# A blockwise triangular inversion on compact 32-wide blocks, and the order of the work around it

## The chip, the cores and the metric

The kernel runs as one program on the 8 cores of one Trainium2 chip. Cores 0 to 3 are one die, cores 4 to 7 the other. Its time is the device time of the slowest core, in microseconds (us). PE is TensorE, DVE is VectorE, ACT is ScalarE; each works through its own list of instructions in the order written, and semaphores make one wait for another. PSUM has 8 banks of 128 partitions by 512 fp32 values; all operands here are fp32, and a fp32 matmul leaves two records in the trace (32 matmuls are x64).

## The reference

One layer of a hybrid decoder: three token-mixing branches, merged by gates, then a convolutional feed-forward part. The change lies in the second branch, RWKV-7, with 8 heads of width 64 over 1024 prompt tokens (and 2 groups of 4 decode tokens per core):

```python
kk = kk / jnp.maximum(jnp.sqrt(jnp.sum(kk * kk, axis=-1, keepdims=True)), 1e-12)
k = hd(k * (1.0 + (a - 1.0) * k_a))
seq = (r, decay, k, v, -kk, kk * a)
def step(s, inp):
    r_t, w_t, k_t, v_t, a_t, b_t = inp
    sa = jnp.einsum('nhvk,nhk->nhv', s, a_t)
    s = (s * w_t[:, :, None, :] + sa[..., None] * b_t[:, :, None, :]
         + v_t[..., None] * k_t[:, :, None, :])
    return s, jnp.einsum('nhvk,nhk->nhv', s, r_t)
y = group_norm(y) * ln_w + ln_b
y = (y + bonus) * g                     # bonus from r, k, v; g from a low-rank gate
```

## The kernel before

The recurrence is not stepped token by token. The 1024 tokens are cut into 16 chunks of 64, and inside a chunk the effect of the `sa` term is a triangular system. So for each chunk and head a unit lower triangular 64x64 matrix must be inverted. Two heads (a pair) are worked on together: 32 matrices, one pair of heads after another, four pairs j = 0 to 3. A *unit* is one of 16 slots of a tile of 128 partitions, with two matrices in its partition halves 0-63 and 64-127.

**The inversion.** `LA` holds the strictly triangular parts, `X` the inverse so far and `XT` its transpose, each 128 x 16 x 64. It doubles the size of the inverted diagonal blocks per level: 1 to 2, 4, 8, 16, 32, 64. Level 0 needs no product (`first_level`, DVE). Levels 1 to 4 do, for each half s of the units (8 units, 16 matrices), the product `yy` = LA times X (PE, 16 matmuls of a 64x64 weight by 64 columns, banks 0 and 1), a copy of it to `Yc` (ACT), the product `zt` = Yc times XT (PE, banks 2 and 3), a masked copy into XT and a 32x32-block transposition of XT into X (DVE: `copy_predicated`, `transpose`). Level 5 joins the two 32-blocks with 32x32 matmuls (`unit32`). Then `XT` is the weight of the products `ux`.

**What stands around it.** While PE inverts pair j, it also makes the inputs of pair j+1: `beside(j, part)` puts a piece of that work (`prep`) into the list by hand. `k0` to `k2`, `v0` to `v2` and `r` are projections of the hidden state (8 matmuls of depth 128 each; "k1", 0, 4 is the first half of k1), `decay`, `rate` and `norm` three matmuls each whose results ACT or DVE take out of banks 6, 7 and 5. DVE has its own `beside`: `decay` (a scan over all tokens and a subtraction), `rate`, `norm` (three reads of banks 6, 7, 5, line 2096), `kp`, `r`, `a`, `b`; ACT has `exps`, `root`, `square`. For j = 3 there is no next pair and `beside` issues the merge gates instead: 24 tiles of 8 matmuls by 134 columns, in banks 5 and 6 in turn, each read by ACT (`save_gate`, line 1580).

**Banks.** `take(b)` makes PE wait until the last reader of bank b is done, `give` says who that is. `prep_bank(j, 5)` is bank 5 for j > 0.

**After the inversion** of pair j come the products of the chunk window, and then 15 steps over the chunks (c = 1 to 15) in which PE and DVE take turns: a matmul, then a scaled copy (`carry`, line 2301), with projections of the next pairs between. The first of them waits for `Gm` (a masked sum over 128x1024, DVE). At the end of pair j: the group norm (`mm(hones, SQ)` into bank 3, read by DVE on line 2361), the first products of pair j+1 (`LA`, banks 0 and 1, and then `KA`, banks 2 and 3), the output gate (bank 1), and `rw_done` once DVE has written the pair's output. `turned` transposes four tiles on PE with the identity; ACT moves each to its place, and from the third on waits for `rw_done` of the pair before.

The group norm's end and the next pair's start, on PE:

```python
if j < 3:
    first_products(j + 1)
pe.wait_ge(sem("gn_fn"), 2 * j + 1)
take(3)
mm(pb[3][:, 0:WN], hones[:], SQ).then_inc(sem("post_done"), 1)
```

Of the kernel before, what the change touches and what calls it, by code (L numbers as in the profile page):

```python
# [107 lines left out]
def trunk(nc, I, O):  # L108
# [5 lines left out]
    with ctx:  # L114
# [33 lines left out]
        low = sb("low", [P, 4, 2])  # L148
        AR = 28000
# [106 lines left out]
        LA, XT, Kt, Vt, X, Bt, Yc = (carve(9652 + o, UN, RCH) for o in (0, 3072, 4096, 5120, 6144, 8192, 9216))  # L256
        Y5 = Yc[:, 0:UN // 2, :].rearrange("p a t -> p (a t)").rearrange("p (u t) -> p u t", t=32)
# [3 lines left out]
        Gm, Sb = Kt, Yc  # L261
# [150 lines left out]

        def units(h):
            return slice(NC // 2 * h, NC // 2 * (h + 1))
# [11 lines left out]
        def prep_bank(j, b):  # L426

            return b if j else 6 if b == 7 else 7

# [210 lines left out]
        def _(pe):  # L640
# [326 lines left out]
            def prep(j, part, lo, hi):  # L967
# [18 lines left out]
                elif part == "r":  # L986
                    project(j, r, prep_bank(j, 5), slice(O0 - 1, O0 + NO), "zr_ev", lo, hi)
# [71 lines left out]

            def first_products(j):  # L1060
# [8 lines left out]
            for j in range(4):  # L1069
# [20 lines left out]
                def yy(l, s):  # L1090
# [4 lines left out]
                    for c, u, q in in_half(s):  # L1095
                        m = mm(by_unit(s)[q, u % 8, :], LA[q, u, :], X[q, u, :])
# [3 lines left out]
                def zt(l, s):  # L1100
# [3 lines left out]
                    for c, u, q in in_half(s):  # L1104
                        m = mm(by_unit(2 + s)[q, u % 8, :], Yc[q, u, :], XT[q, u, :])
# [23 lines left out]

                yy(1, 0)  # L1130
# [3 lines left out]
                beside(j, "decay")  # L1134
# [3 lines left out]
                after_level = {2: [("norm", 0, KT)], 3: [("r", 0, 4)], 4: [("r", 4, 8), ("v0", 0, 1)]}  # L1138
                for l in range(2, LAST):
# [3 lines left out]
                    for fill in after_level[l]:  # L1143
                        beside(j, *fill)

                lo_, hi_ = (lambda q: slice(q.start, q.start + 32)), (lambda q: slice(q.start + 32, q.stop))
                every_unit = [(u, q) for u in range(UN) for q in (half_of(0), half_of(1))]
                for s in range(2):
                    pe.wait_ge(sem("x_ev"), inverse_at(j, LAST - 1, s))
                take(0)  # L1150
                for u, q in every_unit:
                    m = mm(unit32(0)[hi_(q), u, :], LA[lo_(q), u, 32:64], X[lo_(q), u, 0:32])
                m.then_inc(sem("yy_done"), 1)
                give("yy_ev", 0)
                beside(j, "v0", 1, 3)
                pe.wait_ge(sem("yy_ev"), level_at(j, LAST, 0))
                take(2)
                for u, q in every_unit:
                    m = mm(unit32(2)[lo_(q), u, :], Y5[hi_(q), u, :], XT[hi_(q), u, 32:64])
                m.then_inc(sem("zt_done"), 1)  # L1160
                give("zt_ev", 2)
                beside(j, "v0", 3, 7)
# [269 lines left out]
        def _(act):  # L1432
# [164 lines left out]
            def prep(j, part):  # L1597
# [36 lines left out]
                elif part == "r":  # L1634
                    act.wait_ge(sem("proj_done"), base + G + 1)
                    b = prep_bank(j, 5)
# [57 lines left out]
            def inverse_starts(j):  # L1694
# [5 lines left out]
                copy(XT, idS[:, :].unsqueeze(1).to_broadcast([P, UN, RCH])).then_inc(sem("x_unit"), 1)  # L1700

            def products_out(j):

                act.wait_ge(sem("la_done"), j + 1)
                for s in range(2):
                    copy(LA[:, units(s), :], by_unit(s)).then_inc(sem("la_ev"), 1)
# [3 lines left out]
            for j in range(4):  # L1710
# [22 lines left out]
                beside(j, "k2")  # L1733
                for l in range(1, LAST):
                    for s in range(2):
                        act.wait_ge(sem("yy_done"), level_at(j, l, s))
                        copy(Yc[:, units(s), :], by_unit(s)).then_inc(sem("yy_ev"), 1)
# [3 lines left out]
                    beside(j, *{1: ("decay", "square"), 2: ("rate",), 3: ("exps", "norm"), 4: ("root", "r")}[l])  # L1741
                act.wait_ge(sem("yy_done"), level_at(j, LAST, 0))
                copy(Y5, unit32(0)).then_inc(sem("yy_ev"), 1)
                beside(j, "v0")
# [84 lines left out]
        def _(dve):  # L1829
# [247 lines left out]
            def prep(j, part):  # L2077
# [6 lines left out]
                elif part == "decay":  # L2084

                    dve.wait_ge(sem("lora_ev"), 2 * G * j + G)
                    step(v.tensor_tensor_scan(CW, resets[:], WS, 0.0, MUL, ADD))
                    step(tt(WS, CW, WS, SUB), "prep_sums")
                elif part == "rate":
                    dve.wait_ge(sem("lora_ev"), 2 * G * (j + 1))  # L2090
                    step(v.tensor_scalar(TMP, AS, 1.0, par("rw_k_a", j), SUB, MUL))
                    step(stt(Kc, TMP, 1.0, Kc, ADD, MUL))
# [48 lines left out]
            first_pair = {0: "rate", 1: "norm", 4: "r", 5: "a"}  # L2141
# [16 lines left out]
            def levels(t):  # L2158
# [6 lines left out]
                for l in range(LEVELS):  # L2165
# [16 lines left out]
                    elif t == 1 and l in first_pair:  # L2182
                        prep(0, first_pair[l])
# [33 lines left out]
            for t in range(2):  # L2217
# [18 lines left out]
                if t == 0:  # L2236
                    prep(0, "decay")
                    zero_tail(0, 0, 1, 4)
# [6 lines left out]
            eight = lambda m: m.unsqueeze(1).to_broadcast([P, UN // 2, RCH])  # L2245
            in_row = lambda x, s: x[:, units(s), :].rearrange("p u t -> p (u t)")

            def other_way(s):

                step(v.transpose(in_row(X, s), in_row(XT, s)), "x_ev")  # L2250

            def first_level(j):

                dve.wait_ge(sem("x_unit"), j + 1)
                for s in range(2):
                    dve.wait_ge(sem("la_ev"), 2 * j + s + 1)
                    step(v.copy_predicated(XT[:, units(s), :], eight(m_lt[:, 0, :].bitcast(words)), LA[:, units(s), :]))
                    other_way(s)

            first_level(0)  # L2260
# [7 lines left out]
            for j in range(4):  # L2268
# [13 lines left out]
                dve.wait_ge(sem("zt_done"), level_at(j, LAST, 0))  # L2282
                step(v.copy_predicated(XT[:, :, 32:64], m_lt[:, LAST, 32:64].bitcast(words).unsqueeze(1).to_broadcast([P, UN, 32]),
# [233 lines left out]
```

## Time and profile before

| | us |
|---|---|
| median of 3 runs (lowest, highest) | 903.78 (899.24, 906.78) |
| the profiled execution | 897.85 |
| span of its slowest core, core 1 | 896.0 |
| spans of the other cores | 880.1 to 894.5 |
| PE, DVE, ACT busy on core 1 | 797.5, 478.9, 247.9 |
| stretch of pairs 0 to 2 on core 1 (one pair) | 95 each |

All rows and times of the trace below are of core 1 and count from its span's start. The four pairs run from about 328 to 708 us: the inversion of pair 0 begins at 345, of pair 1 at 441, of pair 2 at 537, of pair 3 at 634. Before lie the weights' first loads and the other two branches, behind them the merge and the feed-forward part.

### The profile page before, as it was taken

What the parts mean: (1) busy time and instruction counts of PE and PEld (TensorE: products, weight loads), DVE (VectorE), ACT (ScalarE), POOL (GpSimd) and SP (SyncE); (2) the same over time, 40 slices, a digit from 0 to 9 for tenths busy, and PEclk for the clock granted to TensorE, in tenths of its full rate; (3) what the DMA queues carried; (4) which work ended last, traced back from release to release, by engine and by line L of the source; (5) the groups of instructions that cost most, each with busy time, mean ns of one, the idle gap of its engine ahead of it and who ended that gap; (6) DMA issues with size and microseconds to landing.
All of it is one profiled execution on the core that took longest, in us unless ns stands there. A gap on an engine that the chain in (4) does not pass through costs nothing.

```text
span 896.0 us, 21934 instructions; the slowest of 8 cores (880.1 to 896.0 us)
## 1 busy us (share of the span) xinstructions
PE 797.5 (89%) x9588; PEld 612.9 (68%) x9588; DVE 478.9 (53%) x1098; ACT 247.9 (28%) x530; POOL 75.3 (8%) x217
## 2 busy tenths in 40 slices
PE   4698799989899689799989988997999797999996
PEld 3255566665455457665777567756998796999995
DVE  0448999954167854664675458466134235333335
ACT  3331102040232325401541046203411201322223
POOL 7004970000000000000000000000000000000000
PEclk9789788888779879899999999898999998899998
DMA  8951104032452550002000200002624399899900
GB/s 258 309 171 38 57 0 107 1 101 72 153 188 101 188 148 1 2 3 71 7 2 3 95 7 2 2 23 82 226 105 143 96 285 298 264 286 295 301 19 29
DMA packets 69551, 101.67 MB, mean 113 GB/s; under 512 B 2896, under 2 KB 41424, under 8 KB 69456
## 3 DMA queue, kind: packets, MB, share of 16 engines
q1 hardware_dynamic: 67008, 96.88, 33.8%
q10 hardware_dynamic: 2448, 3.39, 1.3%
q8 instruction: 76, 1.25, 0.6%
q14 instruction: 19, 0.16, 0.1%
HBM read 98.99 MB, written 1.27 MB: 112 GB/s over the span
## 4 chain that ended last, share of the span: by engine, by line
PE 71%; DVE 15%; DMA 7%; ACT 3%; issue 2%; SPq 1%; DVEq 0%; ACTq 0%
PE ps L658 69%; DMA W<-in_w_ada 7%; DVE arena L1843 3%; PE ps L662 2%; DVE arena L2250 1%; DVE mixer L1843 1%; DVE arena L1846 1%; DVE arena L2279 1%; DVE xo L1846 1%; DMA W<-in_w_in 1%; DVE Y L1843 1%; DVE Y L1846 1%; ACT arena L1442 1%; DVE Y L2096 1%; DVE hT L1843 1%
## 5 line engine op out<-in xcount | busy, mean ns | idle before, releaser
L658 PE MATMUL ps<-hT,W 128*128 128x134 f32 (+2 forms) x1520 | 361.7, 389 | 16.3 <-DVE Y L2096 11.6
L658 PEld LDWEIGHTS ps<-hT,W 128*128 128x128 f32 x1520 | 239.4, 201 | 89.4 <-DVE Y L2096 12.0
L658 PEld LDWEIGHTS ps<-arena 64*64 64x64 f32 (+3 forms) x6088 | 181.2, 137 | 93.8 <-issue 57.4
L658 PE MATMUL ps<-arena 64*64 64x64 f32 (+6 forms) x6088 | 217.7, 231 | 26.2 <-DVE arena L2361 5.9
L1442 ACT ACTIVATE arena<-ps 128x512 f32<-128x512 f32 (+9 forms) x188 | 85.4, 480 | 259.3 <-PE ps L658 247.4
L658 PE MATMUL ps<-hT,arena 128*128 128x134 f32 x896 | 108.0, 283 | 4.6 <-DVE hT L2401 4.6
L658 PEld LDWEIGHTS ps<-hT,arena 128*128 128x128 f32 x896 | 106.7, 195 | 5.2 <-issue 4.2
L1846 DVE SCALAR_TENSOR_TENSOR arena<-arena,PAR 128x134 f32<-128x134 f32 x88 | 31.5, 358 | 77.0 <-ACT arena L1810 74.6
L1843 DVE TENSOR_TENSOR arena<-arena 128x200 f32<-128x200 f32 (+13 forms) x84 | 43.2, 514 | 41.1 <-PE ps L658 37.7
L633 POOL COPY arena<-arena 128x4 f32<-128x4 f32 x22 | 4.1, 187 | 597.1 <-DMA arena<-in_conv_state 597.1
L2279 DVE COPY_PREDICATED arena<-mixer,ps 128x512 f32<-128x512 uint32 x32 | 23.5, 733 | 45.2 <-PE ps L658 44.6
L658 PE MATMUL ps<-W,arena 128*32 128x512 f32 x192 | 33.6, 833 | 12.5 <-DMA W<-in_w_ada 12.5
L2301 DVE TENSOR_SCALAR arena<-ps,arena 128x64 f32<-128x64 f32 x64 | 18.1, 284 | 36.0 <-PE ps L658 35.0
L1843 DVE TENSOR_TENSOR hT<-arena 128x134 f32<-128x134 f32 (+1 forms) x38 | 18.8, 496 | 31.2 <-ACT arena L1487 29.6
L1526 ACT ACTIVATE arena<-ps 128x344 f32<-128x344 f32 x18 | 8.2, 457 | 79.0 <-PE ps L658 79.0
L2250 DVE STREAM_TRANSPOSE arena<-arena 128x512 f32<-128x512 f32 x40 | 28.5, 712 | 1.4
L662 PE MATMUL ps<-ident,arena 128*128 128x128 f32 x144 | 20.3, 288 | 9.2 <-DVE flag L1976 8.9
L662 PEld LDWEIGHTS ps<-ident,arena 128*128 128x128 f32 x144 | 18.0, 150 | 12.8 <-DVE flag L1976 9.1
L658 PE MATMUL ps<-arena,ones 128*128 128x344 f32 x48 | 16.1, 501 | 11.9 <-ACT arena L1479 11.9
L1533 ACT ACTIVATE arena<-ps 128x344 f32<-128x344 f32 (+1 forms) x12 | 5.5, 456 | 75.8 <-PE ps L658 75.8
L658 PEld LDWEIGHTS ps<-W,arena 128*32 128x32 f32 x192 | 6.0, 129 | 25.8 <-DMA W<-in_w_ada 14.0
L1843 DVE TENSOR_TENSOR arena<-arena,mixer 128x64 f32<-128x64 f32 (+3 forms) x42 | 19.7, 468 | 4.9 <-ACT arena L1442 3.6
(238 smaller groups left out, 666.3 us busy)
## 6 DMA issues: line engine op xcount, KB each, us to landing
W<-in_w_ada SPq DMA_DIRECT2D x12, 2048.0 KB, 10.2
W<-in_w_in SPq DMA_DIRECT2D x8, 2048.0 KB, 9.3
arena<-in_w_up SPq DMA_DIRECT2D x16, 1024.0 KB, 9.4
arena<-in_w_down SPq DMA_DIRECT2D x8, 1024.0 KB, 7.2
W<-in_w_in SPq DMA_DIRECT2D x13, 512.0 KB, 7.7
W<-in_w_up SPq DMA_DIRECT2D x6, 1024.0 KB, 9.6
arena<-in_w_out SPq DMA_DIRECT2D x2, 2048.0 KB, 12.9
W<-in_w_down SPq DMA_DIRECT2D x3, 1024.0 KB, 6.8
```

The lines of the kernel that those rows point to most:

```text
L633: pool.tensor_copy(u[:, :, NQ:NQ + 2], cvs[:, :, p, :]).then_inc(sem("u_in"), 1)
L658: return nc.tensor.matmul(out, lhsT, rhs, start=start, stop=stop, skip_group_check=True)
L662: return nc.tensor.transpose(out, in_, ident[0:n, 0:n])
L1442: return nc.scalar.activation(out, in_, ACT.Copy)
L1526: yield nc.scalar.activation(dst[:, gcol(g)], bank[:, 0:GW], fn)
L1533: yield nc.scalar.activation(prompt[:, g * GW:g * GW + n], bank[:, 0:n], fn)
L1843: return v.tensor_tensor(out, a, b, op)
L1846: return v.scalar_tensor_tensor(out=out, in0=a, scalar=s, in1=b, op0=op0, op1=op1)
L2096: step(v.tensor_scalar(Zn[:, gcol(g)], pb[prep_bank(j, (6, 7, 5)[g])][:, 0:GW], 1e-24, None, MAX), "sums_ev")
L2250: step(v.transpose(in_row(X, s), in_row(XT, s)), "x_ev")
L2279: step(v.copy_predicated(XT[:, units(s), :], eight(m_lt[:, l, :].bitcast(words)), by_unit(2 + s)), "zt_ev")
L2301: step(v.tensor_scalar(Sb[:, c, :], pb[2 + c % 2][:, col64(c // 2)], PC[:, c:c + 1], None, MUL), "s_ready")
```

## The change

X and XT are kept compact up to level 4 (`X32`, `XT32`: 128 x 16 x 32, a matrix's two 32x32 diagonal blocks one under the other in its 64 partitions). For the 64x64 matmuls the weight must then be block-diagonal: ACT's copies of LA and of each `yy` become two instructions per half that scale one 32-column half by 1 and the other by 0 in the partitions where it must vanish (`in_blocks`, to `LAd` and `Yd`); LA's lower left block goes to `LAo`. Ahead of level 5 ACT spreads XT32 into the full XT in two instructions.

The rest is order. `r` is projected into bank 4 instead of 5 for j > 0. `mm(hones, SQ)` follows the LA products directly, and k1's first half comes behind it; on DVE its reading (line 2361) comes ahead of `first_level`. The output gate of pair j < 3 moves behind the KA products of the next pair. `decay` on PE moves ahead of `yy` of level 1, and ACT reads it ahead of that too. On DVE, `a` moves ahead of the copy `UX`, the subtraction of `decay` and the second half of `rate` become parts of their own (`before`, `faster`) one level later, and `kp` comes after level 4.

```diff
-        LA, XT, Kt, Vt, X, Bt, Yc = (carve(9652 + o, UN, RCH) for o in (0, 3072, 4096, 5120, 6144, 8192, 9216))
+        XT, Kt, Vt, Bt, Sb = (carve(9652 + o, UN, RCH) for o in (3072, 4096, 5120, 8192, 9216))
+        X32, XT32 = (carve(9652 + o, UN, 32) for o in (6144, 6656))
+        LAd, LAo = carve(9652, UN, RCH), carve(11700, UN, 32)
+        Yd = carve(16820, UN, RCH)
...
+        def r_bank(j):
+            return 4 if j else prep_bank(0, 5)
...
-                products(j, 1, 0, "la_done", "la_ev")
-                if j in (1, 2):
-                    beside(j, "k1", 0, 4)
+                products(j, 1, 0, "la_done", "la_ev lo_ev")
+
+            def output_gate(j):
+                take(1)
+                mm(pb[1][:, 0:WN], Lw[:, P * j:P * (j + 1)], Lx[:, WIN]).then_inc(sem("post_done"), 1)
+                give("post_ev", 1)
...
-                        m = mm(by_unit(s)[q, u % 8, :], LA[q, u, :], X[q, u, :])
+                        m = mm(eight32(s)[q, u % 8, :], LAd[q, u, :], X32[q, u, :])
...
-                        m = mm(by_unit(2 + s)[q, u % 8, :], Yc[q, u, :], XT[q, u, :])
+                        m = mm(eight32(2 + s)[q, u % 8, :], Yd[q, u, :], XT32[q, u, :])
...
                 products(j, 2, 2, "ka_done", "ka_ev")
+                if j:
+                    output_gate(j - 1)
...
+                beside(j, "decay")
                 yy(1, 0)
                 yy(1, 1)
                 first_values(0)
                 first_values(1)
-                beside(j, "decay")
...
-                after_level = {2: [("norm", 0, KT)], 3: [("r", 0, 4)], 4: [("r", 4, 8), ("v0", 0, 1)]}
+                after_level = {2: ("norm", 0, KT), 3: ("r", 0, 4), 4: ("r", 4, 7)}
...
+                beside(j, "r", 7, 8)
+                beside(j, "v0", 0, 2)
                 pe.wait_ge(sem("yy_ev"), level_at(j, LAST, 0))
...
                 mm(pb[3][:, 0:WN], hones[:], SQ).then_inc(sem("post_done"), 1)
                 give("post_ev", 3)
-                take(1)
-                mm(pb[1][:, 0:WN], Lw[:, P * j:P * (j + 1)], Lx[:, WIN]).then_inc(sem("post_done"), 1)
-                give("post_ev", 1)
+                if j < 2:
+                    beside(j + 1, "k1", 0, 4)
+                if j == 3:
+                    output_gate(j)
...
+            def in_blocks(dst, src, s):
+                wide_ = src.shape[2] == RCH
+                nc.scalar.activation(dst[:, units(s), LO], src[:, :, LO], ACT.Identity, scale=m_lt[:, LAST, 32:33])
+                return nc.scalar.activation(dst[:, units(s), HI], src[:, :, HI if wide_ else LO], ACT.Identity, scale=m_hi[:, 0:1])
...
-                        copy(Yc[:, units(s), :], by_unit(s)).then_inc(sem("yy_ev"), 1)
+                        in_blocks(Yd, eight32(s), s).then_inc(sem("yy_ev"), 1)
...
+                nc.scalar.activation(XT[:, :, LO], XT32, ACT.Identity, scale=m_lt[:, LAST, 32:33]).then_inc(sem("xt_placed"), 1)
+                nc.scalar.activation(XT[:, :, HI], XT32, ACT.Identity, scale=m_hi[:, 0:1]).then_inc(sem("xt_placed"), 1)
+                beside(j, "r", "v0")
...
-                after_level = {1: ("decay",), 2: ("rate",), 3: ("norm", "kp"), 4: ()}
+                after_level = {1: ("decay",), 2: ("before", "rate"), 3: ("faster", "norm"), 4: ("kp",)}
...
-                        step(v.copy_predicated(XT[:, units(s), :], eight(m_lt[:, l, :].bitcast(words)), by_unit(2 + s)), "zt_ev")
+                        step(v.copy_predicated(XT32[:, units(s), :], eight32_of(m32[:, l, :].bitcast(words)), eight32(2 + s)), "zt_ev")
...
-                beside(j, "r")
+                beside(j, "r", "a")
                 dve.wait_ge(sem("ux_done"), 2 * j + 2)
...
-                if j < 3:
-                    first_level(j + 1)
                 dve.wait_ge(sem("post_done"), 3 * j + 2)
                 step(v.tensor_scalar(PV, pb[3][:, 0:WN], 1.0 / 64, GN_EPS, MUL, ADD), "post_ev")
                 told("gn_ready")
+                if j < 3:
+                    first_level(j + 1)
```

PE between pair 0 and pair 1, before. `64x64 x32` are the LA and then the KA products, `hT,W` k1's two halves, `arena,mixer 128x200` the sum of squares, `arena 128x200` the output gate, `ident` the first transpositions:

```order
L658 MATMUL ps<-arena 64x64 x32
L658 MATMUL ps<-hT,W 128x344 x4
L658 MATMUL ps<-arena,mixer 128x200
L658 MATMUL ps<-arena 128x200
L658 MATMUL ps<-arena 64x64 x32
L658 MATMUL ps<-hT,W 128x344 x4
L662 MATMUL ps<-ident,arena 128x128 x8
```

The same place now:

```order
L669 MATMUL ps<-arena 64x64 x32
L669 MATMUL ps<-arena,mixer 128x200
L669 MATMUL ps<-hT,W 128x344 x4
L669 MATMUL ps<-arena 64x64 x32
L669 MATMUL ps<-arena 128x200
L669 MATMUL ps<-hT,W 128x344 x4
L673 MATMUL ps<-ident,arena 128x128 x8
```

The sum of squares has moved ahead of k1's first half, the output gate behind KA.

ACT around `exps` in pair 0, before: the two copies of `yy` of level 3, then `exps` (a table load and five functions), the two copies of level 4, then `root`:

```order
L1442 ACTIVATE arena<-ps 128x512 x2
L1626 ACT_TABLE_LOAD
L1628 ACTIVATE arena<-arena 128x200
L1629 ACTIVATE arena<-arena 128x16
L1630 ACTIVATE arena<-arena 128x2
L1632 ACTIVATE arena<-arena 128x1032
L1633 ACTIVATE Y<-Y 128x1032
L1442 ACTIVATE arena<-ps 128x512 x2
L1641 ACTIVATE Y<-Y 128x1032
```

The same place now, from the last copy of level 3 on:

```order
L1730 ACTIVATE arena<-ps,mixer 128x8x32
L1731 ACTIVATE arena<-ps,m_hi 128x8x32
L1648 ACT_TABLE_LOAD
L1650 ACTIVATE arena<-arena 128x200
L1651 ACTIVATE arena<-arena 128x16
L1652 ACTIVATE arena<-arena 128x2
L1654 ACTIVATE arena<-arena 128x1032
L1655 ACTIVATE Y<-Y 128x1032
L1730 ACTIVATE arena<-ps,mixer 128x8x32
L1731 ACTIVATE arena<-ps,m_hi 128x8x32
```

Each copy has become two halves; `exps` stands where it stood, between the copies of levels 3 and 4.

DVE behind level 5 of pair 0, before: the end of `r`, then the copy `UX` (128x1024), a memset and the window's masks (64 partitions), then `a` (three rows `1846`) and `b`:

```order
L1846 SCALAR_TENSOR_TENSOR Y<-Y,PAR 128x200
L2287 COPY arena<-ps 128x1024
L2289 MEMSET arena 128x128
L1843 TENSOR_TENSOR arena<-ps,mixer 64x2x64 x2
L1843 TENSOR_TENSOR arena<-ps,mixer 64x256 x2
L1846 SCALAR_TENSOR_TENSOR Y<-Y 128x1032
L1846 SCALAR_TENSOR_TENSOR arena<-Y 128x1024
```

The same place now:

```order
L1883 SCALAR_TENSOR_TENSOR Y<-Y,PAR 128x200
L1883 SCALAR_TENSOR_TENSOR Y<-Y 128x1032
L1883 SCALAR_TENSOR_TENSOR arena<-Y 128x1024
L1883 SCALAR_TENSOR_TENSOR arena<-Y 128x8
L2335 COPY arena<-ps 128x1024
L2337 MEMSET arena 128x128
L1880 TENSOR_TENSOR arena<-ps,mixer 64x2x64 x2
```

`a` has moved ahead of the copy.

## Rows read from the trace of the kernel before

**Rows 1.** Page: the chain that ended last, by engine; the 64x64 matmuls' group.

```profile
PE 71%; DVE 15%; DMA 7%; ACT 3%; issue 2%; SPq 1%; DVEq 0%; ACTq 0%
...
L658 PE MATMUL ps<-arena 64*64 64x64 f32 (+6 forms) x6088 | 217.7, 231 | 26.2 <-DVE arena L2361 5.9
```

**Rows 2.** PE's waits, 328 to 712 us: us in total, times, longest.

```profile
PE ps L658 <- DVE Y L2096: 11.6, 3, 3.9
PE ps L658 <- DVE arena L2361: 5.9, 3, 2.5
```

**Rows 3.** PE's timeline, pair 1: start, us, instruction [idle before <-releaser].

```profile
424.82 2.58 PE L658 MATMUL ps<-hT,W 128*128 128x344 f32 x8
...
429.78 1.16 PE L658 MATMUL ps<-arena 64*64 64x64 f32 x64 [1.70 <-DVE arena L2361]
...
465.20 1.19 PE L658 MATMUL ps<-hT,W 128*128 128x135 f32 x8 [3.87 <-DVE Y L2096]
...
471.75 1.77 PE L658 MATMUL ps<-hT,W 128*128 128x135 f32 x10
474.10 1.20 PE L658 MATMUL ps<-arena 32*32 32x32 f32 x64 [0.59 <-DVE arena L2250]
...
496.35 0.33 PE L658 MATMUL ps<-arena 64*64 64x64 f32 x4 [1.04 <-DVE arena L1843]
```

**Rows 4.** Two microseconds of pair 1: busy by engine, granted clock, DMA.

```profile
468.00:470.00 2.00, 2.00 (x44) 2.00 (x42) 0.00 (x0) 0.67 (x2) 0.00 (x0) 0.52 0.00 0
```

**Rows 5.** PE's timeline, r and level 4 of pairs 0 and 2.

```profile
369.42 2.17 PE L658 MATMUL ps<-hT,W 128*128 128x135 f32 x8 [3.88 <-DVE Y L2096]
...
376.66 1.77 PE L658 MATMUL ps<-hT,W 128*128 128x135 f32 x10
...
560.40 2.17 PE L658 MATMUL ps<-hT,W 128*128 128x135 f32 x8 [3.87 <-DVE Y L2096]
...
567.71 1.77 PE L658 MATMUL ps<-hT,W 128*128 128x135 f32 x10
```

**Rows 6.** PE's timeline in three short stretches, each of one shape.

```profile
447.33 1.08 PE L658 MATMUL ps<-arena 64*64 64x64 f32 x29
...
502.33 0.55 PE L658 MATMUL ps<-arena 64*64 64x4 f32 x14
...
50.83 1.26 PE L658 MATMUL ps<-sel,arena 128*128 128x3 f32 x10
```

**Rows 7.** ACT's timeline, pair 1.

```profile
442.71 0.60 ACT L1442 ACTIVATE arena<-ps 128x512 f32<-128x512 f32 x1 [0.57 <-PE ps L658]
...
460.12 1.28 ACT L1626 ACT_TABLE_LOAD   x1
...
462.03 1.06 ACT L1632 ACTIVATE arena<-arena 128x1032 f32<-128x1032 f32 x1
463.00 1.05 ACT L1633 ACTIVATE Y<-Y 128x1032 f32<-128x1032 f32 x1
```

**Rows 8.** All engines' timeline, start of pair 3.

```profile
618.08 1.99 PE L658 MATMUL ps<-arena 64*64 64x64 f32 x64 [2.52 <-DVE arena L2361]
...
622.79 0.28 ACT L1580 ACTIVATE Y<-ps 128x134 f32<-128x134 f32 x1 [2.58 <-DVE flag L2075]
```

**Rows 9.** DVE's timeline, pair 1.

```profile
448.59 0.74 DVE L2279 COPY_PREDICATED arena<-mixer,ps 128x512 f32<-128x512 uint32 x1 [1.62 <-PE ps L658]
449.37 0.71 DVE L2250 STREAM_TRANSPOSE arena<-arena 128x512 f32<-128x512 f32 x1
...
463.53 1.62 DVE L2096 TENSOR_SCALAR Y<-ps 128x344 f32<-128x344 f32 x3
...
484.98 1.22 DVE L2287 COPY arena<-ps 128x1024 f32<-128x1024 f32 x1 [3.06 <-PE ps L658]
...
489.08 1.23 DVE L1846 SCALAR_TENSOR_TENSOR Y<-Y 128x1032 f32<-128x1032 f32 x1
490.35 1.43 DVE L1846 SCALAR_TENSOR_TENSOR arena<-Y 128x1024 f32<-128x1024 f32 x2
...
503.49 0.42 DVE L1843 TENSOR_TENSOR arena<-ps,arena 128x256 f32<-128x256 f32 x1
```

More of the change, by code:

```diff
@@ L260, in trunk @@
         WX, PQ = carve(21840, UN, P), carve(23888, WN)
-        Gm, Sb = Kt, Yc
+        Gm = Kt
         RL = carve(9652, 2, 2, 2, RCH)
@@ L1705, in products_out @@
                 for s in range(2):
-                    copy(LA[:, units(s), :], by_unit(s)).then_inc(sem("la_ev"), 1)
+                    in_blocks(LAd, by_unit(s), s).then_inc(sem("la_ev"), 1)
+                for s in range(2):
+                    copy(LAo[:, units(s), :], by_unit(s)[:, :, HI]).then_inc(sem("lo_ev"), 1)
             inverse_starts(0)
@@ L1732, in _ @@
                 turned_out(8, Vt, 1)
-                beside(j, "k2")
+                beside(j, "k2", "decay")
                 for l in range(1, LAST):
@@ L1740, in _ @@
                         first_values(1)
-                    beside(j, *{1: ("decay", "square"), 2: ("rate",), 3: ("exps", "norm"), 4: ("root", "r")}[l])
+                    beside(j, *{1: ("square", "rate"), 2: ("norm",), 3: ("exps",), 4: ("root",)}[l])
                 act.wait_ge(sem("yy_done"), level_at(j, LAST, 0))
-                copy(Y5, unit32(0)).then_inc(sem("yy_ev"), 1)
-                beside(j, "v0")
+                copy(Y32, unit32(0)).then_inc(sem("yy_ev"), 1)
+                for s in range(2):
+                    act.wait_ge(sem("zt_ev"), level_at(j, LAST - 1, s))
+                nc.scalar.activation(XT[:, :, LO], XT32, ACT.Identity, scale=m_lt[:, LAST, 32:33]).then_inc(sem("xt_placed"), 1)
+                nc.scalar.activation(XT[:, :, HI], XT32, ACT.Identity, scale=m_hi[:, 0:1]).then_inc(sem("xt_placed"), 1)
+                beside(j, "r", "v0")
                 act.wait_ge(sem("ux_done"), 2 * j + 1)
@@ L2087, in prep @@
                     step(v.tensor_tensor_scan(CW, resets[:], WS, 0.0, MUL, ADD))
+                elif part == "before":
                     step(tt(WS, CW, WS, SUB), "prep_sums")
@@ L2091, in prep @@
                     step(v.tensor_scalar(TMP, AS, 1.0, par("rw_k_a", j), SUB, MUL))
+                elif part == "faster":
                     step(stt(Kc, TMP, 1.0, Kc, ADD, MUL))
@@ L2139, in zero_tail @@
                     step(v.memset(sets[s][i][:, WCH if i == 4 else NC, :], 0.0))
-            first_pair = {0: "rate", 1: "norm", 4: "r", 5: "a"}
+            first_pair = {0: ("rate", "faster"), 1: ("norm",), 4: ("r",), 5: ("a",)}
             over = lambda m, n: m.bitcast(words).unsqueeze(1).to_broadcast([P, n, RCH])
@@ L2182, in levels @@
                     elif t == 1 and l in first_pair:
-                        prep(0, first_pair[l])
+                        for part in first_pair[l]:
+                            prep(0, part)
             def carried(t):
@@ L2237, in _ @@
                     prep(0, "decay")
+                    prep(0, "before")
                     zero_tail(0, 0, 1, 4)
@@ L2256, in first_level @@
                     dve.wait_ge(sem("la_ev"), 2 * j + s + 1)
-                    step(v.copy_predicated(XT[:, units(s), :], eight(m_lt[:, 0, :].bitcast(words)), LA[:, units(s), :]))
+                    for half in (slice(0, 32), slice(32, 64)):
+                        step(v.copy_predicated(XT32[:, units(s), :], eight32_of(m_lt[:, 0, half].bitcast(words)),
+                                               LAd[:, units(s), half]))
                     other_way(s)
+            step(tt(m32[:], m_lt[:, 0:LAST, 0:32], m_lt[:, 0:LAST, 32:64], ADD))
+            step(v.tensor_scalar(m_hi[:], m_lt[:, LAST, 32:33], -1.0, 1.0, MUL, ADD))
+            step(tt(i32[:], idS[:, 0:32], idS[:, 32:64], ADD), "m32_made")
             first_level(0)
```

33 lines of the change are left out of this document (20 added, 13 removed).

## The prediction

> **What bounds the kernel now.** The page's chain comes first: of the work that ended last 71% is PE and 15% DVE, and the 64x64 matmuls are its largest group of instructions, 6,088 records of 231 ns each, most of which overlap [rows 1]. So between 328 and 708 us time is won in two ways: less PE work, or less waiting of PE. PE's waits in that stretch, summed by releaser, show where it stands still [rows 2]. The first line, 11.6 us in three times, is DVE's reading of the norm's sums (L2096); the second, 5.9 us in three times, the reading of the sum of squares (L2361). PE's timeline puts them in place [rows 3]. After level 3, r's first half wants bank 5 and waits 3.87 us. At the pair's start KA wants bank 3 and waits 1.70. Two small ones follow: 0.59 ahead of level 5, 1.04 ahead of the first step over the chunks. Each pair repeats them.
>
> The last view is the granted clock, and it adds a cost that no wait shows. At 468 to 470 us, behind the long wait, it is 0.52: PE is at the lower of its two levels (1.2 GHz) though it works without a gap [rows 4].
>
> **The change part by part.** All terms are made against the profiled execution, 897.85 us; the median of the three runs is 5.9 above it, and the sums are moved by that at the end. A pair has one wait of a kind, and pair 3 has merge gates in place of the next pair's work, so "three times" means the inversions of pairs 0 to 2.
>
> *r in bank 4.* Its readers finished at the end of the pair before, so r waits for nobody: the 11.6 us [rows 2] go. What is late next stands below (exps).
>
> *The clock behind it.* From r's start to the start of its second half lie 6.55 us in pair 1 [rows 3], 7.24 and 7.31 in pairs 0 and 2 [rows 5]. At the full clock this work would take 5.0: 29 records of 64x64 take 1.08 and four take 0.33, so one more costs 30 ns and the 128 records of level 4 some 3.9 [rows 6]; r's eight records have a 128-wide weight, which costs 112 ns each ((1.26-0.25)/9, a tail of a quarter microsecond taken off), with their tail 1.1. The difference is 1.55 + 2.24 + 2.31 = 6.1 us, gone with the wait if nothing as long takes its place.
>
> *Exps uncovered.* ACT runs exps (a table load and five functions, 460.12 to 464.05, 3.93 us [rows 7]) between the copies of level 3 and level 4. Today the wait on bank 5 covers it. Then `zt` of level 4 waits for ACT's copy of `yy`, which is queued behind exps. A copy is now two halves of 256: 0.60 for 512 [rows 7] and 0.28 for 134 [rows 8] give 0.38 each by a straight line, less 0.09 by which two neighbours overlap (1.06 long, begun 0.97 apart [rows 7]), so 0.67. From the last issue of `yy` (level 3, second half) ACT needs a matmul's tail of 0.2 (0.33 - 4 x 0.03 [rows 6]) and then 0.2 + 0.67 + 3.93 + 0.67 = 5.5. PE has two `zt`, r's first half and two `yy`: 4 x 0.87 + 1.1 + 0.15 = 4.7, the 0.15 for hand-overs. PE waits 0.8, three times: -2.4. Bounds: nothing (halves of 0.3, exps without gaps) to 2 us each (halves of 0.6 and hand-overs of 0.4).
>
> *Compact products.* A product stays 32 records with 64-wide weights; only the moving columns fall from 64 to 32. No such shape is in the trace. The nearest rows: 14 records of 64 by 4 columns take 0.55 us, so even 4 columns cost (0.55-0.20)/13 = 27 ns where 64 cost 30 [rows 6]. The weight sets the pace, so 32 columns cost 27 to 28: a product of 32 falls from 0.97 to 0.87, 64 products make **6.4 us**. The other bound is half, as if the columns set the pace: 64 records with 32-wide weight and 32 columns take 1.20 [rows 3], 16 ns each after the tail, so 0.51 a product and 29 us in all. I take the first, since there the weight is the same.
>
> The Trainium skill, "TensorE: Matmul & The Clock Gate", section "LDWEIGHTS (loading the stationary operand)", makes a weight load last by its columns alone, over 1.2 ns: 53 ns for 64 columns. With two heads side by side in the array that would be 27 per record, an estimate that agrees with the row of 4 columns; by it this term is 7.7. The rule speaks against the purpose of compact columns.
>
> *DVE's and ACT's copies.* A masked copy and transposition of a half take 0.74 + 0.71 today [rows 9]; on 256 elements 0.42 each (the last of [rows 9]). That frees DVE by 0.6 per half, but inside a level PE goes on with the other half meanwhile, so I count it where PE waits: ahead of level 5, 0.59 becomes 0.2, three times: 1.2 us. The copies of `LAo` and the spreading into XT (1.1 us of ACT behind level 5's first product) I cost at nothing: v0 and the second product cover them. Without that cover the spreading would cost 1.1 a pair.
>
> *KA at the pair's start.* The sum of squares is read ahead of `first_level` (two halves of 0.74 + 0.71 [rows 9], 2.9 us), so KA's 1.70 goes, in pairs 1 and 2: 3.4. PE then reaches the third transposition sooner, and ACT's copy of that waits for `rw_done`, which moves ahead by about 1.4 of the 1.7 (the transposition's 0.71 and copies still stand ahead of it on DVE; an estimate); 0.3 comes back twice: 2.8 us. In pair 3 KA waits 2.52 and then runs at the lower clock, 1.99 instead of 1.16 [rows 8]. That wait goes too, but the third gate tile needs bank 5, which ACT empties for the first only after a flag of DVE, at 622.79 [rows 8]; `first_level` stays ahead of that flag, which comes only about 1 us sooner. So PE stops there, some 4 us: 0 to 1.7 won, I take 0.7.
>
> *a ahead of UX.* Before the copy `UX` DVE is idle 3.06; `a` takes 1.23 + 1.43 = 2.7 [rows 9] and fits. `Gm` then comes 2.7 sooner than now and its wait of 1.04 goes [rows 3], three times: 3.1. The price, if `a` started late by more than 0.4: UX late by that.
>
> *Costed at nothing:* the output gate behind KA (its 0.3 us of PE only moves), decay a product earlier, `before`, `faster` and `kp` a level later (DVE's readers of these come after level 5). DMA: all weight loads hang on the pairs' progress and shift with them.
>
> Sum: 11.6 + 6.1 - 2.4 + 6.4 + 1.2 + 2.8 + 0.7 + 3.1 = 29.5. 897.85 - 29.5 = 868.4 in the profiled execution's terms, **874** as a median.
>
> **The rivals.**
>
> *Columns set the pace.* Then products fall by 0.46 instead of 0.10: 23 us more. But PE then comes sooner to each hand-over of a level: 12 of them lose about 0.5 (6), and exps is uncovered by 4 x 0.36 = 1.4 more, three times (4.3). Net 12.7: 862. For it speaks the row of 32x32; against it 4 columns at 27 ns.
>
> *The wait only moves.* If ACT's exps ended 3 us later than worked out (its inputs come from DVE's scan and the subtraction, which now lies a level later), PE would wait 3 to 4 us ahead of `zt` of level 4, with the lower clock behind. Terms one to three (15.3) would be nothing, 14 us are left: 890. The trace of before speaks against it: exps had its input when its table was loaded.
>
> *The change doesn't do what it says:* bank 4 is still being read when r comes. Terms one and two go, and exps is covered as now: 14 us are left, 890 too.
>
> *Slower.* The copies are now twice as many instructions in a row on ACT. If a half took as long as a whole, a level's hand-over would leave PE idle each time by more than about 1.7 us (that long a wait left the clock up at KA, 1.16 [rows 3]; 2.52 did not [rows 8]), and levels 2 to 4 would run at the lower clock: 12 products of 0.87, the norm's 1.9 (six records of 344 columns; eight take 2.58 [rows 3]) and r's 1.1 are 13.5 us that double, four times 54, less the 29.5: about 24 slower, 928. For it speaks that four instructions instead of two lie between `yy` and `zt`; against it 0.28 for 134 elements.
>
> **How the numbers follow.** Forecast 0.64, columns 0.14, wait moved 0.14, not done 0.03, slower 0.05. The forecast's own range is 864 to 884: exps from 0 to 2 us each (+2.4, -3.6), the clock's 6.1 half gone, gates 0.7 down or 1 up, the level-5 wait, and products up to 12 us on the other side. The columns' 862 and half of the moved wait belong inside: 859 to 890. About 1% is what a measurement of this kernel can tell from no change: under 894.7 is faster. Moved wait and not-done lie near that edge; I give 0.90 to faster, 0.05 to same, 0.05 to slower.
>
> **What would show it.** In pairs 0 to 2 r has no idle time before it and the clock stays full there; ahead of `zt` of level 4 stands a short wait on ACT's copy, under 2 us; a run of 64x32 records shows 27 to 28 ns each (near 16, the columns did it); KA unwaited in pairs 1 and 2; in pair 3 a new wait of PE on ACT's gate copy, about 4 us; the first chunk step without its 1.04. A pair's period would be some 86 instead of 95. Most wrong would I be if exps or the halves on ACT were longer than worked out: then a wait of over 2 us stands in the levels and the clock's row falls again.

## The result and the profile after

| | before | changed |
|---|---|---|
| median, us (lowest to highest, 21 runs each) | 903.78 (897.65 to 973.96) | 893.44 (884.43 to 905.89) |
| ratio, 95% interval | | 0.9889 (0.9862 to 0.9916) |
| spans of the cores in the profile, us | 880.1 to 896.0 | 875.5 to 894.4 |
| core 1's span, us | 896.0 | 883.9 |

The change makes the kernel some 10 us faster, a third of the 29.5 forecast, and outside the range. The ratio is taken from fast runs alone, as in some runs of any kernel the cores of a die have a lower clock and the time is some per cent longer.

First the page of the changed kernel, taken on its slowest core, core 5: the chain by engine, and the group that answers to [rows 1].

```profile
PE 73%; DVE 12%; DMA 8%; ACT 5%; issue 2%; SPq 1%; DVEq 0%; ACTq 0%
...
L669 PE MATMUL ps<-arena 64*64 64x64 f32 (+7 forms) x6088 | 217.1, 231 | 14.7 <-DVE arena L2239 4.6
```

DVE has lost share of the chain, ACT has gained some, and the mean record of the group, now in part 64x32, still takes 231 ns. From here on all rows are of core 1, like those of before. PE's waits from 328 to 712 us, which answer to [rows 2]:

```profile
PE ps L669 <- ACT Y L1602: 7.9, 3, 4.2
...
PE ps L669 <- ACT arena L1731: 1.3, 3, 0.4
PE ps L669 <- ACT arena L1464: 0.9, 1, 0.9
PE ps L669 <- DVE arena L2407: 0.6, 1, 0.6
PE ps L673 <- ACT arena L1464: 0.6, 2, 0.3
```

Both large waits of before are gone: 11.6 us on the norm's reads, 5.9 on the sum of squares, of which 0.6 is left. In their place stand ACT's gate copies (L1602), up to 4.2 us, and three waits of 0.44 on ACT's half copies (L1731). One wait on a gate copy, behind the last pair's recurrence, stood there before too:

```profile
PE ps L658 <- ACT Y L1580: 2.3, 1, 2.3
```

So some 17 us are gone and about 7 have come. The waits alone do not tell where the rest went.

PE's timeline at levels 3 to 5 does, which answers to [rows 3] at r. First pair 0:

```profile
363.10 4.12 PE L669 MATMUL ps<-arena 64*64 64x32 f32 x128
367.14 1.19 PE L669 MATMUL ps<-hT,W 128*128 128x135 f32 x8
368.26 2.06 PE L669 MATMUL ps<-arena 64*64 64x32 f32 x64
370.76 2.69 PE L669 MATMUL ps<-arena 64*64 64x32 f32 x64 [0.44 <-ACT arena L1731]
373.38 1.72 PE L669 MATMUL ps<-hT,W 128*128 128x135 f32 x6
375.03 1.92 PE L669 MATMUL ps<-arena 32*32 32x32 f32 x64
376.88 3.11 PE L669 MATMUL ps<-hT,W 128*128 128x135 f32 x6
...
461.26 2.06 PE L669 MATMUL ps<-arena 64*64 64x32 f32 x64
463.76 2.06 PE L669 MATMUL ps<-arena 64*64 64x32 f32 x64 [0.44 <-ACT arena L1731]
465.75 0.96 PE L669 MATMUL ps<-hT,W 128*128 128x135 f32 x6
466.99 1.20 PE L669 MATMUL ps<-arena 32*32 32x32 f32 x64 [0.29 <-DVE arena L2292]
468.12 1.65 PE L669 MATMUL ps<-hT,W 128*128 128x135 f32 x6
```

Below the "..." is pair 1: the same instructions and the same wait of 0.44, and then each line is shorter, 0.96 against 1.72, 1.20 against 1.92. In both r follows the products without a wait, as forecast. In both windows the third number from the end is the granted clock:

```profile
372.00:386.00 14.00, 14.00 (x176) 10.59 (x175) 6.91 (x21) 3.54 (x7) 0.00 (x0) 0.52 0.01 3
460.00:474.00 14.00, 13.27 (x296) 10.74 (x294) 10.09 (x25) 8.50 (x17) 0.00 (x0) 1.00 0.01 4
```

In pair 0 PE works without a gap for 14 us at its lower level (1.2 GHz), in pair 1 the clock is the full one. Over the 8 cores this fall comes in 12 of the 24 pairs that have a next pair, once or twice on every core, and each time within 2.3 us of the end of the 0.44 us wait. It costs 2.7 or 5.8 us each: from DVE's scan to its copy `UX` an undisturbed pair takes 29.3 us, a disturbed one 32.0 or 35.1. As the slowest core sets the time, one of those with two falls counts (8.5 us).

In pair 3, PE's timeline:

```profile
599.84 1.99 PE L669 MATMUL ps<-hT,W 128*128 128x134 f32 x16
606.07 6.24 PE L669 MATMUL ps<-hT,W 128*128 128x134 f32 x32 [4.24 <-ACT Y L1602]
...
648.19 0.72 PE L669 MATMUL ps<-hT,W 128*128 128x134 f32 x4
650.35 1.18 PE L669 MATMUL ps<-hT,W 128*128 128x134 f32 x8 [1.43 <-ACT Y L1602]
```

The third gate tile waits 4.24 us, and what follows runs at the lower clock: the 32 records behind it take 6.24 (3.92 in an experiment below). At level 5 another gate tile waits 1.43. On ACT, what its reader stood behind:

```profile
648.31 0.60 ACT L1464 ACTIVATE arena<-ps 128x512 f32<-128x512 f32 x1 [3.92 <-PE ps L669]
648.80 0.71 ACT L1779 ACTIVATE arena<-arena,mixer 128x512 f32<-128x512 f32 x1
649.42 0.71 ACT L1780 ACTIVATE arena<-arena,m_hi 128x512 f32<-128x512 f32 x1
650.03 0.44 ACT L1602 ACTIVATE Y<-ps 128x134 f32<-128x134 f32 x2
```

The two middle rows are the spreading of XT. The gate copies (L1602) are queued behind it.

The losses in one measure: the time from one pair's copy `UX` to the next pair's, core 0, of the kernels below (before's core 1: 95.1, 96.0, 92.6).

| kernel | pairs 0-1 | 1-2 | 2-3 |
|---|---|---|---|
| before | 95.1 | 95.2 | 93.1 |
| changed | 93.0 | 87.3 | 96.0 |
| order alone | 88.8 | 88.9 | 93.1 |
| columns twice | 87.3 | 87.4 | 94.8 |
| pair 3 mended | 89.9 | 93.1 | 87.3 |
| exps shorter | 86.8 | 86.9 | 93.1 |
| both mended | 86.8 | 86.9 | 87.3 |
| compact alone | 99.1 | 97.7 | 94.1 |
| r in bank 4 alone | 91.1 | 92.7 | 92.5 |
| full width, mended | 88.0 | 89.7 | 87.6 |

An undisturbed pair of the changed kernel takes 87.3 instead of 95, eight less. The fall takes up to 5.8 of it back in a pair, and pair 3 takes longer than before: from DVE's reading of the sum of squares to the last copy `UX` 62.1 to 64.5 us over the cores, where it took 55.9 to 56.9.

### The profile page after: what moved, and what is told of

It reads as the page before. It is cut to its first block, busy times and chain, and to the rows that moved or that the text cites. A ratio compares the mean times of both kernels' runs of the same rounds, so it can differ in the third digit from the quotient of the medians.

```text
span 894.4 us, 22018 instructions; the slowest of 8 cores (875.5 to 894.4 us)
## 1 busy us (share of the span) xinstructions
PE 808.6 (90%) x9588; PEld 623.4 (70%) x9588; DVE 461.6 (52%) x1109; ACT 262.4 (29%) x586; POOL 74.4 (8%) x217
## 4 chain that ended last, share of the span: by engine, by line
PE 73%; DVE 12%; DMA 8%; ACT 5%; issue 2%; SPq 1%; DVEq 0%; ACTq 0%
PE ps L669 71%; DMA W<-in_w_ada 7%; DVE arena L1880 2%; PE ps L673 1%; DVE mixer L1880 1%; DVE arena L1883 1%; DVE xo L1883 1%; DMA W<-in_w_in 1%; DVE Y L1880 1%; DVE arena L2300 1%; DVE hT L1880 1%; ACT hT L1516 1%; ACT arena L1654 0%; ACT L1648 0%; ACT Y L1655 0%
## 5 line engine op out<-in xcount | busy, mean ns | idle before, releaser
L669 PE MATMUL ps<-hT,W 128*128 128x134 f32 (+2 forms) x1520 | 371.9, 397 | 10.0 <-ACT Y L1602 7.9
L669 PEld LDWEIGHTS ps<-hT,W 128*128 128x128 f32 x1520 | 247.7, 207 | 85.4 <-issue 10.0
L669 PE MATMUL ps<-arena 64*64 64x64 f32 (+7 forms) x6088 | 217.1, 231 | 14.7 <-DVE arena L2239 4.6
L1464 ACT ACTIVATE arena<-ps 128x512 f32<-128x512 f32 (+10 forms) x156 | 64.7, 446 | 200.0 <-PE ps L669 186.8
L669 PE MATMUL ps<-W,arena 128*32 128x512 f32 x192 | 31.4, 786 | 13.6 <-DMA W<-in_w_ada 13.6
L2326 DVE COPY_PREDICATED arena<-m,ps 128x256 f32<-128x256 uint32 x32 | 14.3, 446 | 48.0 <-PE ps L669 47.5
L1730 ACT ACTIVATE arena<-ps,mixer 128x256 f32<-128x256 f32 x40 | 19.0, 475 | 21.7 <-PE ps L669 20.8
L1880 DVE TENSOR_TENSOR arena<-arena,mixer 128x64 f32<-128x64 f32 (+3 forms) x42 | 21.7, 516 | 3.9 <-ACT arena L1464 2.5
```

The source lines that it names most:

```text
L669: return nc.tensor.matmul(out, lhsT, rhs, start=start, stop=stop, skip_group_check=True)
L1464: return nc.scalar.activation(out, in_, ACT.Copy)
L1730: nc.scalar.activation(dst[:, units(s), LO], src[:, :, LO], ACT.Identity, scale=m_lt[:, LAST, 32:33])
L1880: return v.tensor_tensor(out, a, b, op)
L2326: step(v.copy_predicated(XT32[:, units(s), :], eight32_of(m32[:, l, :].bitcast(words)), eight32(2 + s)), "zt_ev")
```

## The experiments

The kernel before took 912 us in the runs beside the experiments, so only the ratios to it are compared.

**The order alone.** The inversion is put back to full width, copies, masks and spreading with it; the rest is as changed:

```diff
-                        m = mm(eight32(s)[q, u % 8, :], LAd[q, u, :], X32[q, u, :])
+                        m = mm(by_unit(s)[q, u % 8, :], LA[q, u, :], X[q, u, :])
...
-                        in_blocks(Yd, eight32(s), s).then_inc(sem("yy_ev"), 1)
+                        copy(Yc[:, units(s), :], by_unit(s)).then_inc(sem("yy_ev"), 1)
```

> The new order alone: r in bank 4, sum of squares, a, decay, kp and the rest stand as in the changed kernel, but the inversion works on full 64-wide X and XT with plain copies, as before. Theory A (the compact products don't run faster, and their thin columns let the clock fall in one or two pairs of a core, and the spreading of XT on ACT holds a merge gate in pair 3): a product of 64 columns takes no longer than one of 32, no fall of the clock between levels 3 and 5 of pairs 0 to 2 (5.8 us come back), no wait of 1.4 us at pair 3's level 5 and no low clock behind it (5 us): 10 to 12 us faster than the changed kernel, ratio to the kernel before about 0.976. Theory of the prediction (compact products save 6.4 us, columns aside): 3 to 6 us slower than the changed kernel, ratio about 0.994.

Measured: 0.9921 (0.9884 to 0.9958). Theory A's 0.976 lies outside, the 0.994 of the prediction's theory inside, but not for its reason, as the rows show; nor is it clearly slower than the changed kernel's 0.9889. Theory A missed because of another wait. PE's timeline of core 1, pair 0:

```profile
358.85 3.95 PE L666 MATMUL ps<-arena 64*64 64x64 f32 x128
362.73 1.19 PE L666 MATMUL ps<-hT,W 128*128 128x135 f32 x8
363.85 4.30 PE L666 MATMUL ps<-arena 64*64 64x64 f32 x128
368.07 0.96 PE L666 MATMUL ps<-hT,W 128*128 128x135 f32 x6
371.15 1.20 PE L666 MATMUL ps<-arena 32*32 32x32 f32 x64 [2.12 <-DVE arena L2281]
```

DVE's full-size copies and transpositions of level 4 are late for level 5 by 2.1 us; with the compact ones it was 0.29. And the clock still falls, with 64 columns, in 8 of the 24 pairs, now at this wait, so the fall that theory A ruled out is there too. The product's rate, though, is settled: four products of 64 columns take 3.95, of 32 columns 4.12.

**Columns twice.** Weights, copies and order as in the changed kernel, but 64 columns move, the 32 twice:

```diff
-                        m = mm(eight32(s)[q, u % 8, :], LAd[q, u, :], X32[q, u, :])
+                        m = mm(by_unit(s)[q, u % 8, :], LAd[q, u, :], twice(X32[q, u, :]))
...
+        def twice(x):
+            return x.unsqueeze(1).to_broadcast([x.shape[0], 2, 32])
```

> The changed kernel, but each product of levels 1 to 4 streams its 32 columns twice (64 moving columns, the second 32 results are not read); weights, copies, waits and order stay. Theory A (few columns per weight load let the clock fall): the falls between levels 3 and 5 of pairs 0 to 2 are gone, a pair takes 87 us in each of the three, 4 to 8 us faster than the changed kernel although PE does more, ratio about 0.982. Theory B (the wait of 0.44 us on ACT ahead of the last products of level 4 makes the clock fall): the falls stay, the time is that of the changed kernel within 2 us, ratio about 0.989.

Measured: 0.9811 (0.9761 to 0.9862). PE's timeline of core 1, pair 0:

```profile
354.69 4.17 PE L672 MATMUL ps<-arena 64*64 64x64 f32 x128
...
362.38 2.08 PE L672 MATMUL ps<-arena 64*64 64x64 f32 x64 [0.39 <-ACT arena L1734]
364.39 0.96 PE L672 MATMUL ps<-hT,W 128*128 128x135 f32 x6
365.64 1.20 PE L672 MATMUL ps<-arena 32*32 32x32 f32 x64 [0.29 <-DVE arena L2295]
```

PE streams twice as much, takes 4.17 instead of 4.12 for it, still waits 0.39, and the clock no longer falls: no pair of 24 is disturbed. So behind a wait this short the fall needs the thin columns.

**Pair 3 mended.** `first_level(3)` behind v and KA, and gate tile 9 read ahead of the spreading (tile 10 behind it, as now):

```diff
-                if j < 3:
+                if j < 2:
                     first_level(j + 1)
                 beside(j, "v")
...
+                if j == 3:
+                    first_level(3)
                 beside(j, "k", "kk")
...
                 copy(Y32, unit32(0)).then_inc(sem("yy_ev"), 1)
+                if j == 3:
+                    save_gate(9)
```

> The changed kernel with pair 3's start mended: the first level of pair 3's inversion comes on DVE behind v and KA instead of ahead of v, and ACT reads the gate tile 9 ahead of the spreading of XT. If these two waits of PE (4.25 and 1.43 us) and the lower clock behind them are what pair 3 lost: from the reading of the sum of squares to the last copy of UX 57 us instead of 62 to 64, 5 to 7 us faster than the changed kernel, ratio about 0.982. If the low clock in pair 3 comes from the compact products themselves, the waits go and the stretch stays at 60 or more: 1 to 3 us, ratio about 0.987.

Measured: 0.9812 (0.9758 to 0.9867). PE's timeline of core 1:

```profile
596.45 1.99 PE L669 MATMUL ps<-hT,W 128*128 128x134 f32 x16
599.90 3.92 PE L669 MATMUL ps<-hT,W 128*128 128x134 f32 x32 [1.46 <-ACT Y L1602]
...
640.63 1.18 PE L669 MATMUL ps<-hT,W 128*128 128x134 f32 x8 [0.21 <-ACT Y L1602]
```

The waits have shrunk from 4.24 and 1.43 to 1.46 and 0.21. With them the low clock is gone from this stretch on all cores but core 2: 55.6 us from the reading of the sum of squares to the last copy `UX` on six cores, 56.1 and 57.1 on the others, against 62.1 to 64.5. The falls of pairs 0 to 2 remain (13 of 24).

**Exps shorter.** The last exponential, 1.05 us of ACT, moves behind the copies of level 4:

```diff
                     nc.scalar.activation(CW, CW, ACT.Exp, scale=C_DECAY).then_inc(sem("decays"), 1)
+                    if not j:
+                        prep(j, "late")
+                elif part == "late":
                     nc.scalar.activation(WS, WS, ACT.Exp, scale=-C_DECAY).then_inc(sem("decays"), 1)
...
-                    beside(j, *{1: ("square", "rate"), 2: ("norm",), 3: ("exps",), 4: ("root",)}[l])
+                    beside(j, *{1: ("square", "rate"), 2: ("norm",), 3: ("exps",), 4: ("late", "root")}[l])
```

> The changed kernel, but the last of the five exps (1.05 us of ACT) comes behind the copies of level 4, so that the copy for which PE waits 0.44 us is no longer late. Theory B (that wait makes the clock fall): wait and falls of pairs 0 to 2 gone, 6 to 8 us faster, ratio about 0.981. Theory A (few columns do): the wait goes, the falls stay on every core, 0 to 2 us faster, ratio about 0.988.

Measured: 0.9771 (0.972 to 0.9822). PE's timeline of core 1, pair 0:

```profile
360.61 4.12 PE L669 MATMUL ps<-arena 64*64 64x32 f32 x128
364.66 0.96 PE L669 MATMUL ps<-hT,W 128*128 128x135 f32 x6
365.90 1.20 PE L669 MATMUL ps<-arena 32*32 32x32 f32 x64 [0.29 <-DVE arena L2295]
```

The wait of 0.44 is gone, the columns are as thin as ever, and again no pair of 24 is disturbed. Theory B had said that the wait makes the fall, theory A that the columns do. Each cure works alone, so in this place the fall takes both, the 0.44 us and the thin columns.

**Both mended.** The last two edits together.

> The changed kernel with the last of the exps behind the copies of level 4 and with pair 3's start mended. If the two losses (the falls of the clock in pairs 0 to 2, and pair 3's two waits with the low clock behind them) are separate, the gains add: no fall between levels 3 and 5 in any pair, a pair's period 86.8 us, and from the reading of the sum of squares to the last copy of UX 55.6 us: 12 to 14 us faster than the changed kernel, ratio to the kernel before 0.969. If PE then only reaches another wait of the gates earlier, pair 3 keeps 60 us or more and the ratio is that of the shorter exps alone, 0.977.

Measured: 0.9722 (0.969 to 0.9755), 885.22 us beside 911.75. The gains add: 86.8, 86.9 and 87.3 us between the copies on core 0, no fall on any core up to the last copy `UX`. It is 2.8% faster than the kernel before, the changed kernel 1.1%.

**Both mended and columns twice.**

> The same two edits, and each product of levels 1 to 4 streams its 32 columns twice (the second results are not read). If thin columns cost something beyond the falls behind a wait, it is faster than with the two edits alone by over 2 us; if a record's time is that of its weight, it is the same within 2 us, ratio 0.969 too, a product of 32 records at 1.0 us.

Measured: 0.97 (0.9657 to 0.9743), the same within the interval. Without the wait thin columns cost nothing that this can tell, and double columns nothing either.

**Compact alone.** The kernel before with the compact inversion and nothing of the order:

> The kernel before with the compact inversion alone; the order, r's bank and everything around stay as before. If compact products don't run faster and what moved the time is the order: r's wait of 3.9 us stays in all three pairs with the lower clock behind it, DVE's halved copies take the small wait ahead of level 5 away: 0 to 3 us faster or slower than before, ratio 0.997 to 1.004. If the thin columns lengthen the stretch at the lower clock behind r's wait: 5 to 15 us slower, ratio 1.006 to 1.016. By the prediction's term for the products: 7 us faster, 0.992.

Measured: 1.0164 (1.012 to 1.0208), slower, at the end of the second expectation. PE's timeline of core 1, pair 0, first of the kernel before, then of this one:

```profile
371.52 5.21 PE L658 MATMUL ps<-arena 64*64 64x64 f32 x128
...
365.21 2.17 PE L665 MATMUL ps<-hT,W 128*128 128x135 f32 x8 [2.77 <-DVE Y L2119]
367.31 7.04 PE L665 MATMUL ps<-arena 64*64 64x32 f32 x128
374.27 2.98 PE L665 MATMUL ps<-hT,W 128*128 128x135 f32 x10
```

Behind r's wait, shorter now than 3.9, the four products of level 4 take 7.04 us, where they took 5.21, and the ten records behind them 2.98 instead of 1.77 [rows 5]. Over all cores the clock falls in each of the 24 pairs, as it did before, but stays low for 10 to 17 us instead of up to 6.8: with thin columns it stays low for longer.

**r in bank 4 alone.** The kernel before with one bank changed:

```diff
-                    project(j, r, prep_bank(j, 5), slice(O0 - 1, O0 + NO), "zr_ev", lo, hi)
+                    project(j, r, (4 if j else prep_bank(0, 5)), slice(O0 - 1, O0 + NO), "zr_ev", lo, hi)
...
-                    b = prep_bank(j, 5)
+                    b = 4 if j else prep_bank(0, 5)
```

> The kernel before with r in bank 4 and nothing else. By the prediction's first two terms 17.7 us, less what takes the wait's place. As the trace of before has it, ACT's copy behind exps is then 0.1 to 0.3 us late and DVE, with the norm's reads and kp ahead of level 4, some 2 us late ahead of level 5: 3 pairs of (3.9 + 2.0 - 2.2) = 11 us faster, ratio 0.988. Rival: the wait of 2 us ahead of level 5 brings the low clock in its turn, and only 5 us are left, 0.994.

Measured: 0.9864 (0.9837 to 0.9892), as expected in the first case: one bank number gives as much as the whole change. PE's timeline of core 1, pair 0:

```profile
363.79 4.06 PE L658 MATMUL ps<-arena 64*64 64x64 f32 x122
367.78 1.77 PE L658 MATMUL ps<-hT,W 128*128 128x135 f32 x10
371.25 1.20 PE L658 MATMUL ps<-arena 32*32 32x32 f32 x64 [1.71 <-DVE arena L2250]
```

The wait ahead of level 5 is 1.71 instead of 0.59, as DVE is now late there. The rival of this expectation holds in part: at 64 columns, behind that wait, the clock still falls in 15 of the 24 pairs, and from DVE's scan to the copy `UX` these take 30.8 to 32.5 us instead of 29.3.

**Full width, mended.** The order alone with exps shorter, `first_level(3)` behind v and KA, and on DVE the second half of rate a level later:

```diff
-                after_level = {1: ("decay",), 2: ("before", "rate"), 3: ("faster", "norm"), 4: ("kp",)}
+                after_level = {1: ("decay",), 2: ("before", "rate"), 3: ("norm",), 4: ("faster", "kp")}
```

> The new order with the full-width inversion of the kernel before, the last of the exps behind the copies of level 4, pair 3's first level behind v and KA, and on DVE the second half of rate behind level 4 (1.2 us that stood ahead of level 4's transpositions, which were 2.1 us late for level 5 in the order alone). If the compact inversion gives only what the shorter DVE and ACT copies give (1.5 us at a pair's start and some 1 us at level 5): 1 to 2 us a pair slower than the compact kernel with both mends, ratio 0.974 to 0.978. If compactness is worth nothing once the waits are gone: 0.972. If it is worth the 6.4 us of the prediction's term: 0.979 or more, with products of 32 records longer than 1.03 us.

Measured: 0.9803 (0.9725 to 0.988). The interval holds all of the expected cases but 0.972. Products of 32 records take 1.0 us there, so what full width loses lies elsewhere: PE still waits 1.4 us for DVE ahead of level 5, and behind that wait the clock falls in 7 of the 24 pairs (28.7 us from scan to `UX` become 30.3 or 31.8).

**The gate's reading alone.** Exps shorter, and of pair 3's two mends only `save_gate(9)` ahead of the spreading:

> The changed kernel with the shorter exps and, of pair 3's two mends, only the reading of gate tile 9 ahead of the spreading of XT. If the spreading on ACT is what a merge gate waits for at pair 3's level 5: no wait of 1.4 us there, from the reading of the sum of squares to the last copy of UX 60 us on every core (61.4 to 64.3 with the shorter exps alone), the first wait of 4.2 us stays; 2 to 4 us faster than with the shorter exps alone, ratio 0.974. The other mend is then worth some 4 us more.

Measured: 0.9752 (0.9683 to 0.9821). The interval is too wide to tell it from exps shorter alone; the trace is not: 60.2 to 60.9 us from the reading of the sum of squares to the last copy `UX` on cores 0 to 3 against 61.4 to 62.1, and the 4.2 us wait remains. The other mend gives the rest, down to 55.6 with both.

## Why the prediction was wrong

The direction was right, the size was not. By its own steps, in its order:

- *r in bank 4*, 11.6 us: right. r follows the products without a wait in all three pairs, and the bank alone gives 0.9864.
- *The clock behind it*, 6.1 us: it failed. The low clock at r is gone, but in half the pairs the clock now falls a little further on, behind 0.44 us of waiting. A core loses 5.8 to 8.5 us by that, about as much as this term gave. The prediction knew the place (exps uncovered) and the consequence (the rival in which the wait only moves), but let the rival begin when exps end 3 us late. It took from KA that 1.70 us leaves the clock up. At KA that holds on every core, but at another place it does not: in *r in bank 4 alone* the clock falls behind 1.71 us in 15 of 24 pairs though 64 columns move, and with thin columns 0.44 is enough. The length of the wait alone did not decide.
- *Exps uncovered*, -2.4: the wait came where it was forecast, 0.44 instead of 0.8. A copy of two halves takes longer than worked out (0.47 each, begun 0.37 apart, 0.84 instead of 0.67), the functions follow each other as before.
- *Compact products*, 6.4 us: the second failed term, nothing instead: 32 columns take no less time than 64. Two records begin every 58 to 59 ns in the changed kernel and in the one before alike; 4.12 against 3.95 us for 128 is in the hand-over between the halves. The bound from 4 columns, 27 ns, was read from 14 records less an assumed tail, too thin a base for a difference of 3 ns. The rule weighed there pointed the right way: by the Trainium skill, "TensorE: Matmul & The Clock Gate", section "LDWEIGHTS (loading the stationary operand)", the load goes by the weight's columns, which stayed 64. Its 53 ns for a load lies below the 58 to 59 seen per two records, so the 7.7 estimated from it did not come either.
- *Copies*, 1.2 us: 0.59 became 0.29 [rows 3], 0.9 us in all. Here compactness does help: full width waits 2.1 in the new order.
- *KA*, 2.8 us: right. No wait in pairs 1 and 2, and the two transposition waits are 0.3 each, as forecast.
- *Pair 3*, 0.7 us won: the third failed term, 6 to 8 us lost instead (from the reading of the sum of squares to the last copy `UX` core 0 took 56.5 us before and takes 64.3 now). The stop of some 4 us came (4.24). But the prediction weighed only the wait against the wait before, not the lower clock behind it, and costed the spreading of XT at nothing with v0 as its cover. In pair 3 gate tiles stand in v0's place, and a tile's reader is queued behind the spreading: 1.43 us. With pair 3 mended the stretch takes 55.6.
- *a ahead of UX*, 3.1 us: right; the first chunk step has no wait.
- *The rivals:* that the columns set the pace fell with the products. The slower one had the lower clock as its consequence, but not its cause: a half copy takes 0.47 us where a whole took 0.60, so no hand-over leaves 1.7 us. A long stretch at the lower clock comes in compact alone, behind r's wait.

For core 0 the stretches add up. From the scan of pair 0 to the last copy `UX` it took 316.7 us before and takes 305.6 now, some 11 less. Up to pair 3's reading of the sum of squares 19.0 are won (260.3 to 241.3): nearly 25 for the three pairs, less one fall of 5.8. In pair 3 7.8 are lost again. The single terms above do not place all of the 25, and what is missing stays open.

What stays open is which pair a fall hits: the same instructions with the same wait leave the clock up in one pair and lower it in the next, and it differs from core to core. Why thin columns make the difference is open too; the runs show only that they do.

The Trainium skill, "TensorE: Matmul & The Clock Gate", section "A second HAM failure mode: psum-queue depth-cycling", says of a bf16 kernel with 512 moving columns that frequent short idle times between groups of matmuls made the clock go back and forth. The traces agree in part: here one idle time of 0.44 us a pair goes ahead of the fall, and behind 0.39 us with the columns doubled the clock stays up.

## What to carry to other kernels

Before matmuls are made thinner, read whether their pace is set by the moving columns at all; here 32 and 64 columns run at the same pace. A short wait among thin matmuls can lower the clock for longer than the wait itself (0.44 us, then up to 14), so take away the last half microsecond; where the wait is that short, streaming the columns twice helped as well. With wide columns it took more: behind waits of 1.4 to 2.1 us ahead of level 5 the clock fell in 7 to 15 of 24 pairs. When a wait is removed, follow each part of the work separately: a wait hidden in three pairs by the next pair's work stands open in the last, which has none.

## What the runs showed that was not expected

- The same weights with 32 or 64 moving columns: 4.12 and 4.17 us for 128 records, the waits between them included.
- With thin columns the clock falls for up to 14 us after a wait of 0.44 us, in 12 of 24 pairs; with double columns or without that wait in none of 24.
- The compact inversion alone makes the kernel 1.6% slower, though each of its DVE copies is shorter (0.45 us instead of 0.74).
